# A hybrid decoder layer on eight cores: order of the first unit, reload of unit 2's weights, order at the last unit and size of the last output pieces

## The chip, the cores and the metric

The kernel runs on the 8 cores of one Trainium2 chip, each core with its own batch row of 4096 positions; nothing is exchanged between them. The time is device microseconds of the slowest core, as the median of several runs.

## What is computed

For x of shape (8, 4096, 1024) in float32, cut to what matters:

```python
xn = rms_norm(x, ln_g)
proj = einsum('bsd,de->bse', xn, w_in)          # w_in: 1024 x 6144
b_gate, c_gate, x_conv, g_conv, x_lru, g_lru = split(proj, 6)
y_conv = b_gate * causal_conv_w3(c_gate * x_conv)
y_conv = rms_norm_per_head(y_conv, 8 heads) * conv_out_g * silu(g_conv)
u = causal_conv_w4(x_lru) + lru_conv_b
r, i = sigmoid(u @ w_a + b_a), sigmoid(u @ w_i + b_i)   # 16 blocks of 64 x 64
a = exp(8 * r * log_sigmoid(lam))
h_t = a_t * h_(t-1) + sqrt(1 - a_t ** 2) * i_t * u_t
y_lru = rms_norm_per_head(h, 16 heads) * lru_out_g * silu(g_lru)
out = rms_norm(x + concat(y_conv, y_lru) @ w_out, final_g)
```

## The kernel before

Channels lie on the 128 partitions and positions run along the free axis. A macro tile has 1024 positions, and for each of the four the kernel goes through 8 blocks of 128 channels: 32 units `u`. A unit makes six projections, named by kind: X (input of the recurrence), XC, CC and BB (the convolution's input and its two gates), GL and GC (the silu paths). Each is done in two halves of 512 positions, with 8 matmuls over the 1024 inputs per half (`proj`), into the PSUM banks 0 to 3 in turn. The order of the twelve halves is a table: `ORDER0` for unit 0, `ORDER1` for units 1 to 8, `ORDER` for the others. A half may be written once the bank's last content has been read, so the table also says for whose reader a projection waits.

Behind some of the projections TensorE does the block-diagonal gates (`gate`, R and I, two halves each, which need `cast_u` of VectorE behind the three taps `tap_u`), and for the unit before the sums of squares per head (`norm_conv`, `norm_lru`). From unit 9 on each unit also carries one output tile of 128 positions: 16 matmuls of 512 columns for each half (`out_half`), added to x (`add_out`), then the final norm. Gates, norms, output halves and the transpositions of the start share banks 4 to 7 in the order of a list, `aux`; a use waits until the use four places before it has been read (`aux_free`). Behind unit 31 (`u == NU`, 32) TensorE does half 0 of output tile 23, 14 of the 16 chunks of tile 24 half 0 ("early"), the norms of unit 31, half 1 of tile 23, then the early chunks of the other halves of tiles 24 and 25, their last two chunks, and the tiles 26 to 31.

The order of work on each engine is written out by hand, in `pe_program`, `act_program`, `dve_program`, `pool_program` and `sp_program`; every engine goes through its own list in order and waits on semaphores.

Start: 8 token tiles of 128 positions come by SP's queue. For each, ScalarE takes the sum of squares (`square_row`) and the root as exp(-0.5 ln) (`rstd_in`), VectorE scales (`mk_xn`), TensorE transposes (`transposes`), and VectorE or ScalarE copies the bank out (`put_xT`; `copy_xT` for tiles 4 and 5). X of unit 0 is made tile by tile (`proj_first`, 8 matmuls of 128 columns). Later tiles use a pow on GpSimd (`pow_in`) in place of ScalarE's root, with `stat_in` of VectorE ahead of it. Unit 0's weights of five kinds come as float32 on SP's queue and VectorE casts them (`cast_first`); all others are cast by the transfer itself on GpSimd's queue: unit 0's BB and unit 1 kind by kind (`cast_kind`), each later unit whole, behind the last projection of the unit two before it (`cast_w`), as there are two weight buffers.

End: the last tile's second half is added, its squares summed on ScalarE, the root is taken, and then ScalarE scales columns 0 to 511 and VectorE 512 to 1023 of a product with final_g that was made ahead (`end_act`, `end_dve`, `end_product`), each with its own transfer.

## Time and profile before

| | us |
|---|---|
| median of 3 runs | 967.53 |
| the runs | 966.51, 967.53, 998.17 |
| profiled execution, its own time | 966.73 |
| its span, slowest core (5) | 965.6 |
| spans of the 8 cores | 963.1 to 965.6 |

| engine, core 5 | busy us | share |
|---|---|---|
| TensorE matmul | 945.4 | 98% |
| ScalarE | 821.2 | 85% |
| VectorE | 790.8 | 82% |
| GpSimd | 151.9 | 16% |

The span goes from the first to the last instruction of a core. Busy time is the union of an engine's instructions; matmuls overlap, so 3056 of them with a mean of 380 ns were busy 682.6 us. Idle time ahead of an instruction stands in brackets, with what ended it. The granted clock is TensorE's, as a share of 2.4 GHz.

### The profile page before, as it was taken

The page shows a single profiled execution, that of the slowest core. Times are in us where ns is not written, and L with a number is a line of the kernel's source. Part 1 is how long each engine was busy: PE and PEld are TensorE (multiplying, and loading weights), DVE is VectorE, ACT ScalarE, POOL GpSimd, SP SyncE. Part 2 cuts the span into 40 slices and gives each one's busy share as a digit, 9 for nine tenths or more (in the row PEclk, how much of TensorE's full clock was granted, in tenths as well). Part 3 has the DMA queues.
Part 4 walks back from the last instruction along what each step waited for, and adds up shares of the span by engine and source line. Part 5 has one row for each costly group of instructions (what it writes and reads, how often), then busy time and mean ns, then how long its engine had stood idle before and what let it go on. Part 6 is the DMA issues. An engine that isn't in the chain of part 4 may idle for free.

```text
span 965.6 us, 16923 instructions; the slowest of 8 cores (963.1 to 965.6 us)
## 1 busy us (share of the span) xinstructions
PE 945.4 (98%) x4656; PEld 420.3 (44%) x4656; DVE 790.8 (82%) x849; ACT 821.2 (85%) x1173; POOL 151.9 (16%) x274
## 2 busy tenths in 40 slices
PE   5999999999999999999999999999999999999997
PEld 3544444444444444444444444444444444444443
DVE  4799999998888888888888898888787787788544
ACT  5799999999988988988988988988888988888522
POOL 1222222221111112221112211111000001100000
PEclk9999999999999999999999999999999999999999
DMA  8888877787545566455566555655334555330342
GB/s 256 166 153 151 135 131 134 132 150 143 100 111 118 106 135 138 106 110 119 105 134 140 107 109 119 104 113 120 71 79 81 99 110 109 76 79 18 96 171 109
DMA packets 47467, 114.51 MB, mean 119 GB/s; under 512 B 28177, under 2 KB 28305, under 8 KB 43538
## 3 DMA queue, kind: packets, MB, share of 16 engines
q0 software_dynamic: 6624, 53.48, 34.8%
q1 hardware_dynamic: 40322, 59.59, 22.0%
q8 instruction: 42, 0.69, 0.3%
q14 instruction: 47, 0.39, 0.1%
q10 hardware_dynamic: 432, 0.37, 0.1%
HBM read 143.83 MB, written 16.78 MB: 166 GB/s over the span
## 4 chain that ended last, share of the span: by engine, by line
PE 94%; ACT 2%; DMA 1%; DVE 1%; issue 1%; SPq 0%; POOL 0%; ACTq 0%; DVEq 0%; POOLq 0%
PE ps L465 67%; PE ps L575 22%; PE ps L512 1%; DMA Y<-x 1%; PE ps L524 1%; PE ps L515 1%; PE ps L540 1%; ACT cS L691 0%; PE ps L544 0%; SPq L267 0%; PE ps L529 0%; DVE l L1059 0%; POOL sti L362 0%; ACT xnT L704 0%; PE ps L478 0%
## 5 line engine op out<-in xcount | busy, mean ns | idle before, releaser
L465 PE MATMUL ps<-xnT,wbuf 128*128 128x512 bf16 x3056 | 682.6, 380 | 0.8 <-ACT l L724 0.5
L465 PEld LDWEIGHTS ps<-xnT,wbuf 128*128 128x128 bf16 x3056 | 295.3, 98 | 370.0 <-issue 22.6
L575 PE MATMUL ps<-wout,Y 128*128 128x512 bf16 x1024 | 230.5, 381 | 0.3 <-ACT cA L813 0.3
L575 PEld LDWEIGHTS ps<-wout,Y 128*128 128x128 bf16 x1024 | 100.5, 98 | 122.4 <-issue 2.9
L967 DVE SCALAR_TENSOR_TENSOR l<-l,PAR,l 128x1024 f32<-128x1024 f32 x96 | 123.2, 1283 | 11.9 <-ACT l L724 3.0
L1002 DVE SCALAR_TENSOR_TENSOR cB<-cA,PAR,cB 128x1024 f32<-128x1024 f32 x64 | 82.1, 1283 | 6.6 <-POOL cA L389 3.4
L367 POOL TENSOR_TENSOR sto<-sto,mhalf 128x1 f32<-128x1 f32 x31 | 30.5, 984 | 356.1 <-DVE sto L1077 356.1
L1105 DVE TENSOR_TENSOR xr<-ps,xr 128x512 f32<-128x512 f32 x56 | 38.3, 687 | 52.7 <-PE ps L575 52.7
L1059 DVE TENSOR_TENSOR_SCAN l<-l,HS 128x1024 f32<-128x1024 f32 x32 | 75.2, 2351 | 7.5 <-DVE l L1051 7.5
L746 ACT ACTIVATE cSG<-ps 128x512 f32<-128x512 f32 x64 | 37.8, 591 | 34.1 <-PE ps L465 33.8
L1045 DVE SCALAR_TENSOR_TENSOR l<-l,l 128x1024 f32<-128x1024 f32 x32 | 39.2, 1224 | 31.1 <-ACT l L761 31.1
L813 ACT ACTIVATE cA<-ps,epsb 128x512 f32<-128x512 f32 x64 | 40.5, 687 | 16.3 <-PE ps L524 16.3
L753 ACT ACTIVATE l<-ps,PAR 128x512 f32<-128x512 f32 x64 | 44.6, 698 | 8.9 <-PE ps L512 6.9
L691 ACT ACTIVATE cS<-xin 128x1024 bf16<-128x1024 f32 x28 | 30.4, 1084 | 24.0 <-DVE xin L1105 24.0
L691 ACT ACTIVATE cS<-xr 128x1024 bf16<-128x1024 f32 x27 | 28.5, 1057 | 25.9 <-DVE xr L1105 25.9
L362 POOL TENSOR_TENSOR sti<-sti,mhalf 128x1 f32<-128x1 f32 x24 | 28.7, 1198 | 118.9 <-DVE sti L1071 118.9
L400 POOL COPY HS<-l 128x1 f32<-128x1 f32 x32 | 19.7, 615 | 174.1 <-DVE l L1059 174.1
L724 ACT ACTIVATE l<-ps,PAR 128x512 f32<-128x512 f32 x64 | 46.5, 783 | 0.0
L1051 DVE TENSOR_TENSOR l<-l 128x1024 f32<-128x1024 f32 x32 | 39.2, 1226 | 8.2 <-ACT l L773 7.5
L1008 DVE TENSOR_TENSOR cB<-ps,cB 128x512 f32<-128x512 f32 x64 | 41.2, 686 | 3.2
L740 ACT ACT_TABLE_LOAD x32 | 41.1, 1283 | 1.9 <-PE ps L465 1.4
L988 DVE TENSOR_TENSOR cA<-ps,cB 128x512 f32<-128x512 f32 x64 | 41.8, 684 | 1.0 <-PE ps L465 0.9
(104 smaller groups left out, 1143.0 us busy)
## 6 DMA issues: line engine op xcount, KB each, us to landing
wbuf<-w_in_r POOLq DMA_DIRECT2D x30, 1536.0 KB, 14.6
xin<-x SPq DMA_DIRECT2D x28, 512.0 KB, 5.3
xr<-x SPq DMA_DIRECT2D x28, 512.0 KB, 14.1
out<-xr SPq DMA_DIRECT2D x27, 512.0 KB, 2.7
Y<-x SPq DMA_DIRECT2D x8, 512.0 KB, 11.4
wout<-w_out_r POOLq DMA_DIRECT2D x8, 512.0 KB, 15.7
l<-w_in_r SPq DMA_DIRECT2D x4, 512.0 KB, 13.8
out<-xin SPq DMA_DIRECT2D x4, 512.0 KB, 2.7
```

The costliest lines, as they stand in the source:

```text
L465: last = h.matmul(b, lhsT=wbuf[s][:, kk, k, :], rhs=xnT[m % 2][:, k, half(i)], start=(k == 0), stop=(k == NK - 1))
L575: last = h.matmul(bank[b], lhsT=y_block(m, t, c), rhs=wout[:, c, half(i)], start=(c == 0), stop=(c == 15))
L691: h.activation(out=junk, in_=buf, func=AF.Square, accum_out=acc[:, 0:1]).then_inc(a_SQ, 1)
L724: h.activation(out=l2[u % 2][:, half(i)], in_=pbank(u, "X", i), func=AF.Identity, scale=PW(j, P_LW + 3), bias=PW(j, P_LB)).then_inc(a_U, 1)
L740: h.activation(out=l5[u % 2][:, half(i)], in_=pbank(u, "GL", i), func=AF.Silu).then_inc(a_SL, 1)
L753: h.activation(out=l3[:, half(i)], in_=bank[abank("R", n)], func=AF.Tanh, scale=0.5, bias=PW(u % 8, P_BAH)).then_inc(a_TR, 1)
L813: h.activation(out=cA[:, half(i)], in_=bank[abank("NC", n)], func=AF.Ln, scale=1.0 / 128, bias=epsb[:]).then_inc(a_LC, 1)
L967: h.scalar_tensor_tensor(out=b[:], in0=l1[:, 3 - k:TS + 3 - k], scalar=PW(j, P_LW + 3 - k), in1=b[:], op0=ALU.mult, op1=ALU.add).then_inc( ...
L988: h.tensor_tensor(out=cA[:, 2 + i * H:2 + (i + 1) * H], in0=pbank(u, "CC", i), in1=cB[:, half(i)], op=ALU.mult).then_inc(v_CX, 1)
L1002: h.scalar_tensor_tensor(out=cB[:], in0=cA[:, 2 - k:TS + 2 - k], scalar=PW(j, P_CW + 2 - k), in1=cB[:], op0=ALU.mult, op1=ALU.add).then_in ...
L1008: h.tensor_tensor(out=cB[:, half(i)], in0=pbank(u, "BB", i), in1=cB[:, half(i)], op=ALU.mult).then_inc(v_Y, 1)
L1059: h.tensor_tensor_scan(out=l2[u % 2][:], data0=l3[:], data1=l4[:], initial=HS[:, j:j + 1], op0=ALU.mult, op1=ALU.add).then_inc(v_H, 1)
```

## The change

Unit 0: CC moves ahead of the gates and GL, GC behind them (`ORDER0`, `pe_program`); XC half 0 is projected ahead of the transposition of tile 4; 8, 12 and 6 small matmuls whose result nobody reads are put in (`keep_warm`). The roots of tiles 5 and 6 go from ScalarE to VectorE and GpSimd; ScalarE copies tiles 5 and 6 and casts GL, VectorE copies tile 4. ScalarE copies half 1 of X ahead of the first silu, and the silus and squares are set anew among the tanh; VectorE copies the exchanged gate weights, makes i times u and scales tile 8 later. Unit 2's weights come kind by kind, each once unit 0's two halves of that kind are done (`cast_second`). Behind unit 31 half 1 of output tile 23 comes ahead of tile 24's early chunks and of the norms. The last half of the last tile is made and added in two quarters of 256 columns, and ScalarE scales 384 columns at the end, VectorE 640. Cut to its core:

```diff
@@ -28,12 +29,16 @@
 ORDER0 = (("X", 0), ("XC", 0), ("GL", 0), ("X", 1), ("GC", 0), ("XC", 1),
-          ("GL", 1), ("GC", 1), ("CC", 0), ("CC", 1), ("BB", 0), ("BB", 1))
+          ("CC", 0), ("CC", 1), ("GL", 1), ("GC", 1), ("BB", 0), ("BB", 1))
...
 FIRST = ("X", "XC", "GL", "GC", "CC")
+CAST_BY_DVE = ("X", "XC", "GC", "CC")
+ROOT_BY_ACT = (0, 1, 2, 3, 4, 7)
...
@@ -166,19 +172,27 @@
-        if g in (4, 5):
-            return a_XT, g - 3
-        return v_XT, g + 1 if g < 4 else g - 1
+        if g in (5, 6):
+            return a_XT, g - 4
+        return v_XT, g + 1 if g < 5 else g - 1
+    def pow_at(g):
+        return g - 4 if g < 8 else g - 5
...
     def w_ready(u, kind):
-        if u == 0 and kind in FIRST:
-            return v_W, FIRST.index(kind) + 1
+        if u == 0 and kind == "GL":
+            return a_W, 1
+        if u == 0 and kind in CAST_BY_DVE:
+            return v_W, CAST_BY_DVE.index(kind) + 1
         if u < 2:
             return d_wk[u][KINDS.index(kind)], 16
-        return d_w[u % 2], 16 * (u // 2)
+        if u == 2:
+            return d_w2[KINDS.index(kind)], 16
+        return d_w[u % 2], 16 * (u // 2 - (u % 2 == 0))
@@ -208,11 +222,13 @@
             aux.append(("O", 2 * out_of(u)))
+        if u == NU:
+            aux.append(("O", 2 * out_of(u) + 1))
         if 1 <= u <= NU:
...
             aux += [("NL", 2 * u - 2), ("NL", 2 * u - 1)]
-        if out_of(u) is not None:
+        if out_of(u) is not None and u != NU:
             aux.append(("O", 2 * out_of(u) + 1))
@@ -333,7 +349,7 @@
         h.wait_ge(v_end, 1)
-        h.dma_start(out=out_d[LAST * 128:, H:], in_=last_p[:, H:]).then_inc(d_end, 16)
+        h.dma_start(out=out_d[LAST * 128:, CUT:], in_=last_p[:, CUT:]).then_inc(d_end, 16)
         for g in range(NG - 4, LAST):
@@ -344,8 +360,15 @@
+    def cast_second(h, kind):
+        k = KINDS.index(kind)
+        h.wait_ge(e_proj[kind], 2)
+        h.dma_start(out=wbuf[0][:, k, :, :].rearrange("p k e -> p (k e)"),
+                    in_=win_d[2, :, k * 1024:(k + 1) * 1024]).then_inc(d_w2[k], 16)
     def cast_w(h, u):
-        if not 2 <= u < NU:
+        if not 2 < u < NU:
             return
...
@@ -412,6 +435,8 @@
         halo_a(h, 0)
+        pow_in(h, 5)
+        pow_in(h, 6)
         h.wait_ge(d_ws[FIRST.index("GL")], 16)
@@ -420,10 +445,22 @@
                 halo_x(h, u)
+            if u == 0:
+                cast_second(h, "X")
+                save_x(h, u)
+                cast_second(h, "XC")
+                cast_second(h, "CC")
+                pow_in(h, 8)
+                save_a(h, u)
+                cast_second(h, "GL")
+                cast_second(h, "GC")
+                cast_second(h, "BB")
+                pow_in(h, 9)
+                load_wout(h, u)
+                save_h(h, u)
+                continue
             if u < NU:
                 save_x(h, u)
-            if u == 0:
-                pow_in(h, 8)
             if out_of(u) is not None and out_of(u) != LAST:
...
@@ -480,6 +517,11 @@
+    def keep_warm(h, n):
+        for _ in range(n):
+            h.matmul(bank[2][:, 0:128], lhsT=idb[:], rhs=idb[:], start=True, stop=True)
     def aux_free(h, kind, k):
@@ -575,6 +617,19 @@
             last.then_inc(e_O, 1)
+    def out_quarter(h, q):
+        m, t = divmod(LAST, 8)
+        if q == 2:
+            b = aux_free(h, "O", 2 * LAST + 1)
+        else:
+            b = abank("O", 2 * LAST - 2)
+            h.wait_ge(v_O, 2 * LAST - 1)
+        for c in range(16):
+            last = h.matmul(bank[b][:, 0:256], lhsT=y_block(m, t, c), rhs=wout[:, c, q * 256:(q + 1) * 256],
+                            start=(c == 0), stop=(c == 15))
+        last.then_inc(e_O, 1)
@@ -613,12 +668,15 @@
             if u == 0:
+                proj(h, u, 1)
                 transposes(h, 4)
-                proj(h, u, 1)
+                keep_warm(h, 8)
                 transposes(h, 5)
+                proj_first(h, 4)
+                keep_warm(h, 12)
+                proj_first(h, 5)
                 transposes(h, 6)
-                proj_first(h, 4)
-                proj_first(h, 5)
+                keep_warm(h, 6)
                 transposes(h, 7)
@@ -636,6 +694,7 @@
             if u == NU:
+                out_half(h, out_of(u), 1)
                 out_half(h, NG - 8, 0, "early")
@@ -646,7 +705,10 @@
                 proj(h, u, 4)
-            if out_of(u) is not None and out_of(u) not in (NG - 8, NG - 7):
+            if out_of(u) == LAST:
+                out_quarter(h, 2)
+                out_quarter(h, 3)
+            elif out_of(u) is not None and u != NU and out_of(u) not in (NG - 8, NG - 7):
                 out_half(h, out_of(u), 1)
@@ -655,16 +717,14 @@
                     proj(h, u, 7)
-                    proj(h, u, 8)
-                    proj(h, u, 9)
                 gate(h, u, 0, 0)
...
                     proj(h, u, 7)
-                    proj(h, u, 8)
-                    proj(h, u, 9)
+                proj(h, u, 8)
+                proj(h, u, 9)
                 proj(h, u, 10)
...
@@ -837,16 +897,21 @@
         h.wait_ge(v_O, 2 * LAST + 2)
-        h.activation(out=junk[:, half(1)], in_=last_x[:, half(1)], func=AF.Square, accum_out=st[:, 1:2]).then_inc(a_last, 1)
+        h.activation(out=junk[:, 512:768], in_=last_x[:, 512:768], func=AF.Square, accum_out=st[:, 1:2]).then_inc(a_last, 1)
         h.wait_ge(a_last, 3)
-        h.activation(out=st[:, 0:1], in_=st[:, 1:2], func=AF.Ln, scale=1.0 / D, bias=st[:, 3:4]).then_inc(a_last, 1)
+        h.activation(out=st[:, 0:1], in_=st[:, 1:2], func=AF.Identity, scale=1.0 / D, bias=st[:, 3:4]).then_inc(a_last, 1)
+        h.wait_ge(v_O, 2 * LAST + 3)
         h.wait_ge(a_last, 4)
-        h.activation(out=st[:, 2:3], in_=st[:, 0:1], func=AF.Exp, scale=-0.5).then_inc(a_last, 1)
+        h.activation(out=junk[:, 768:], in_=last_x[:, 768:], func=AF.Square, accum_out=st[:, 1:2]).then_inc(a_last, 1)
         h.wait_ge(a_last, 5)
+        h.activation(out=st[:, 3:4], in_=st[:, 1:2], func=AF.Ln, scale=1.0 / D, bias=st[:, 0:1]).then_inc(a_last, 1)
+        h.wait_ge(a_last, 6)
+        h.activation(out=st[:, 2:3], in_=st[:, 3:4], func=AF.Exp, scale=-0.5).then_inc(a_last, 1)
+        h.wait_ge(a_last, 7)
         h.wait_ge(v_last, 1)
-        h.activation(out=last_p[:, half(0)], in_=last_p[:, half(0)], func=AF.Copy, scale=st[:, 2:3]).then_inc(a_end, 1)
+        h.activation(out=last_p[:, 0:CUT], in_=last_p[:, 0:CUT], func=AF.Copy, scale=st[:, 2:3]).then_inc(a_end, 1)
         h.wait_ge(a_end, 1)
-        h.dma_start(out=out_d[LAST * 128:, 0:H], in_=last_p[:, half(0)]).then_inc(d_end, 16)
+        h.dma_start(out=out_d[LAST * 128:, 0:CUT], in_=last_p[:, 0:CUT]).then_inc(d_end, 16)
@@ -857,14 +922,18 @@
             square_row(h, "in", g)
-            rstd_in(h, g)
+            if g in ROOT_BY_ACT:
+                rstd_in(h, g)
             if g == 0:
...
                 h.activation(out=PAR[:, :, P_C], in_=PAR[:, :, P_C], func=AF.Ln, bias=oneb[:]).then_inc(a_par, 1)
-        copy_xT(h, 4)
         copy_xT(h, 5)
+        h.wait_ge(d_ws[FIRST.index("GL")], 16)
+        h.activation(out=wbuf[0][:, KINDS.index("GL"), :, :].rearrange("p k e -> p (k e)"), in_=w_stage["GL"][:],
+                     func=AF.Copy).then_inc(a_W, 1)
+        copy_xT(h, 6)
         h.wait_ge(v_par, 3)
@@ -898,19 +967,19 @@
                 copy_xc(h, u, 0)
-                silu_l(h, u, 0)
                 copy_x(h, u, 1)
                 tap_x(h, u, 1)
+                silu_l(h, u, 0)
                 silu_c(h, u, 0)
                 copy_xc(h, u, 1)
-                silu_l(h, u, 1)
-                silu_c(h, u, 1)
                 square_row(h, "in", 8)
                 tanh_r(h, u, 1)
+                silu_l(h, u, 1)
                 tanh_i(h, u, 0)
                 square_row(h, "in", 9)
+                silu_c(h, u, 1)
                 mult(h, u)
@@ -1080,10 +1149,10 @@
         s = g % 8
-        if g < 8:
-            h.wait_ge(a_RI, g + 1)
+        if g in ROOT_BY_ACT:
+            h.wait_ge(a_RI, ROOT_BY_ACT.index(g) + 1)
         else:
-            h.wait_ge(p_PI, g - 7)
+            h.wait_ge(p_PI, pow_at(g))
         if g >= 2:
@@ -1113,18 +1182,24 @@
-    def end_product(h, i):
-        buf, sr, so, n = xr_of(LAST - 3)
-        h.wait_ge(so, 16 * n)
-        h.wait_ge(v_O, 2 * LAST + i + 1)
-        h.tensor_tensor(out=last_p[:, half(i)], in0=last_x[:, half(i)], in1=fgb[:, half(i)], op=ALU.mult).then_inc(v_last, 1)
+    def add_quarter(h, q):
+        b = abank("O", 2 * LAST + 1 if q == 2 else 2 * LAST - 2)
+        cols = slice(q * 256, (q + 1) * 256)
+        h.wait_ge(e_O, 2 * LAST + q)
+        h.tensor_tensor(out=last_x[:, cols], in0=bank[b][:, 0:256], in1=last_x[:, cols], op=ALU.add).then_inc(v_O, 1)
+    def end_product(h, cols, n):
+        buf, sr, so, k = xr_of(LAST - 3)
+        h.wait_ge(so, 16 * k)
+        h.wait_ge(v_O, 2 * LAST + n)
+        h.tensor_tensor(out=last_p[:, cols], in0=last_x[:, cols], in1=fgb[:, cols], op=ALU.mult).then_inc(v_last, 1)
     def end_dve(h):
-        end_product(h, 1)
-        h.wait_ge(v_last, 2)
-        h.wait_ge(a_last, 5)
-        h.tensor_scalar(out=last_p[:, half(1)], in0=last_p[:, half(1)], scalar1=st_o[LAST % 2][:, 2:3], scalar2=None,
+        end_product(h, slice(768, 1024), 3)
+        h.wait_ge(v_last, 3)
+        h.wait_ge(a_last, 7)
+        h.tensor_scalar(out=last_p[:, CUT:], in0=last_p[:, CUT:], scalar1=st_o[LAST % 2][:, 2:3], scalar2=None,
                         op0=ALU.mult).then_inc(v_end, 1)
@@ -1165,11 +1240,13 @@
         put_xT(h, 3)
-        for g in (4, 5, 6):
-            mk_xn(h, g)
-        cast_first(h, "GL")
+        mk_xn(h, 4)
+        stat_in(h, 5)
+        mk_xn(h, 5)
+        stat_in(h, 6)
+        put_xT(h, 4)
+        mk_xn(h, 6)
         mk_xn(h, 7)
-        put_xT(h, 6)
         put_xT(h, 7)
@@ -1203,18 +1280,18 @@
                 cast_u(h, u)
-                spread_exchanged(h)
                 mul_c(h, u, 0)
...
                 tap_c(h, u, 1)
-                mk_xn(h, 8)
                 tap_c(h, u, 2)
-                iu(h, u)
-                stat_in(h, 9)
+                spread_exchanged(h)
                 mul_b(h, u, 0)
                 mul_b(h, u, 1)
+                iu(h, u)
+                mk_xn(h, 8)
+                stat_in(h, 9)
                 drive(h, u)
@@ -1222,6 +1299,8 @@
                 add_out(h, out_of(u), 0)
+            if u == NU:
+                add_out(h, out_of(u), 1)
             if 1 <= u <= NU:
@@ -1232,8 +1311,11 @@
             if out_of(u) == LAST:
-                end_product(h, 0)
-            if out_of(u) is not None:
+                end_product(h, half(0), 1)
+                add_quarter(h, 2)
+                end_product(h, slice(512, 768), 2)
+                add_quarter(h, 3)
+            elif out_of(u) is not None and u != NU:
                 add_out(h, out_of(u), 1)
```

## Rows read from the trace of the kernel before

**Rows 1.** Spans and mean granted clock of two of the cores.

```profile
core 5: 965.6 us, clock 0.996
...
core 7: 964.5 us, clock 0.999
```

**Rows 2.** TensorE in order of time, core 5: start, duration, line, work, idle before.

```profile
22.07 0.84 PE L551 MATMUL ps<-idb,xn 128*128 128x128 bf16 x8 [1.27 <-DVE xn L1092]
22.70 3.37 PE L465 MATMUL ps<-xnT,wbuf 128*128 128x512 bf16 x8
...
28.50 0.61 PE L551 MATMUL ps<-idb,xn 128*128 128x128 bf16 x8
28.94 1.89 PE L465 MATMUL ps<-xnT,wbuf 128*128 128x512 bf16 x8
...
31.56 10.52 PE L465 MATMUL ps<-xnT,wbuf 128*128 128x512 bf16 x48
...
50.23 3.61 PE L465 MATMUL ps<-xnT,wbuf 128*128 128x512 bf16 x16 [0.37 <-DVE cB L1008]
...
54.75 1.89 PE L465 MATMUL ps<-xnT,wbuf 128*128 128x512 bf16 x8 [0.48 <-ACT l L724]
```

**Rows 3.** VectorE in order of time, core 5, start of the kernel.

```profile
34.13 4.06 DVE L967 SCALAR_TENSOR_TENSOR l<-l,PAR,l 128x1024 f32<-128x1024 f32 x3 [3.03 <-ACT l L724]
...
39.01 0.69 DVE L975 CAST lUH<-l 128x1024 bf16<-128x1024 f32 x1
```

**Rows 4.** ScalarE in order of time, core 5, start of the kernel.

```profile
23.73 0.29 ACT L697 ACTIVATE sti<-sti,epsb 128x1 f32<-128x1 f32 x1
...
24.25 1.06 ACT L691 ACTIVATE cS<-Y 128x1024 bf16<-128x1024 f32 x1
...
30.91 1.28 ACT L740 ACT_TABLE_LOAD   x1 [1.36 <-PE ps L465]
...
32.70 0.59 ACT L712 ACTIVATE l<-ps 128x512 f32<-128x512 f32 x1
...
45.87 1.28 ACT L769 ACT_TABLE_LOAD   x1
```

**Rows 5.** GpSimd in order of time, core 5, start of the kernel.

```profile
25.85 3.82 POOL L344 DMA_DIRECT2D wbuf<-w_in_r  x7
...
44.03 1.60 POOL L362 TENSOR_TENSOR sti<-sti,mhalf 128x1 f32<-128x1 f32 x1 [10.36 <-DVE sti L1071]
49.62 0.55 POOL L362 TENSOR_TENSOR sti<-sti,mhalf 128x1 f32<-128x1 f32 x1 [4.00 <-DVE sti L1071]
```

**Rows 6.** TensorE in order of time, last 75 us: core 5, and the last row core 7.

```profile
893.02 6.64 PE L575 MATMUL ps<-wout,Y 128*128 128x512 bf16 x30
900.18 0.64 PE L524 MATMUL ps<-cFO,ones 64*64 64x512 bf16 x4 [0.52 <-DVE cFO L1014]
...
901.68 0.40 PE L540 MATMUL ps<-lUH,ones 64*64 64x512 bf16 x2 [0.63 <-ACT lUH L803]
902.39 57.53 PE L575 MATMUL ps<-wout,Y 128*128 128x512 bf16 x258 [0.31 <-ACT cA L813]
...
902.66 55.84 PE L575 MATMUL ps<-wout,Y 128*128 128x512 bf16 x258 [0.31 <-ACT cA L813]
```

**Rows 7.** Busy us per stretch, core 5: TensorE, weights, VectorE, ScalarE, GpSimd; clock, DMA share, GB/s.

```profile
902.30:906.00 3.70, 3.61 (x10) 1.38 (x11) 0.60 (x1) 3.52 (x5) 0.00 (x0) 0.58 0.00 0
```

**Rows 8.** All engines in order of time, core 5, behind the last matmul.

```profile
960.03 0.69 DVE L1105 TENSOR_TENSOR xr<-ps,xr 128x512 f32<-128x512 f32 x1 [1.12 <-PE ps L575]
960.81 0.63 ACT L840 ACTIVATE cS<-xr 128x512 bf16<-128x512 f32 x1 [1.45 <-DVE xr L1105]
...
962.32 0.49 DVE L1127 TENSOR_SCALAR xin<-xin,sto 128x512 f32<-128x512 f32 x1 [0.81 <-ACT sto L844]
962.37 0.72 ACT L847 ACTIVATE xin<-xin,sto 128x512 f32<-128x512 f32 x1
```

**Rows 9.** The tile wbuf between 24 and 75 us, core 5: its transfers, issue to landing.

```profile
DMA to landing us min/median/max: 10.2/13.5/16.1
```

More of the change, by code:

```diff
@@ L21 @@
 PC = 18
+CUT = 384
 LN_HALF = math.log(0.5)
@@ L138, in build_program @@
     d_ws = [sem("d_ws" + k) for k in FIRST]
-    v_W = sem("v_W")
+    v_W, a_W = sem("v_W"), sem("a_W")
     d_wk = [[sem("d_wk%d%s" % (u, k)) for k in KINDS] for u in range(2)]
+    d_w2 = [sem("d_w2" + k) for k in KINDS]
     d_wo = [sem("d_wo%d" % i) for i in range(8)]
@@ L360, in pow_in @@
         s = g % 8
-        h.wait_ge(v_IS, g - 7)
+        h.wait_ge(v_IS, pow_at(g))
         h.tensor_tensor(out=st_i[s][:, 2:3], in0=st_i[s][:, 1:2], in1=mhalf[:], op=ALU.pow).then_inc(p_PI, 1)
@@ L446, in proj @@
         if kind == "X" and m == 0:
-            h.wait_ge(*xt_done(5))
+            h.wait_ge(*xt_done(6))
             h.wait_ge(*xt_done(7))
@@ L698, in rstd_in @@
                      bias=epsb[:]).then_inc(a_LI, 1)
-        h.wait_ge(a_LI, g + 1)
+        h.wait_ge(a_LI, ROOT_BY_ACT.index(g) + 1)
         h.activation(out=st_i[s][:, 2:3], in_=st_i[s][:, 1:2], func=AF.Exp, scale=-0.5).then_inc(a_RI, 1)
```

## The prediction

> **What bounds the kernel now.** I read the span of every core first. They lie within 2.5 us of each other, and the slowest, core 5, has both the longest span and one of the lowest mean clocks [rows 1]. Then I read TensorE's order of time over the first 75 us [rows 2] and over the last 75 us [rows 6]. The reader should look there only at the brackets with idle time and at how long a run of equal matmuls takes. A run of 48 matmuls of 512 columns takes 10.52 us with the drain of the last, so one costs about 0.216 us, and one of 128 columns about 0.055 us. Between 60 and 900 us the view of what TensorE waits for has no row at all: the middle is matmuls end to end, and the change moves nothing into or out of it. What can be won lies in four places: the start up to the first long run at 31.56 us, two brackets of 0.37 and 0.48 us behind it [rows 2], three brackets of 0.52, 0.63 and 0.31 us where the last unit ends [rows 6], and the chain behind the last matmul, from 959.92 us (902.39 + 57.53) to 965.6 us [rows 1, 6, 8]. A fifth is the granted clock: in core 5 the projection XC of half 0 took 3.37 us where GL of half 0 took 1.89 us [rows 2], and the last run of 258 matmuls took 57.53 us where core 7 needed 55.84 us [rows 6]. The clock was 0.58 of 2.4 GHz just behind the brackets at 900 to 902 us [rows 7], that is, mostly at its 1.2 GHz level. This dip cost core 5 1.69 us that core 7 did not pay.
>
> **The change, part by part.**
>
> The start. T(g) is the transposition of token tile g, XL(g) its first projection. Before, TensorE is through with XL(3) at about 20.7 us and waits 1.27 us for T(4), until 22.07 us [rows 2]. Now XC of half 0 goes into that hole: 8 matmuls, 1.73 us, to 22.4 us. T(4) follows (its operand is ready by 22.07 us), then 8 fillers of 0.055 us each, to 23.3 us. XC stays ahead of all this at no price, as the hole covers it.
>
> VectorE and ScalarE set the rest. ScalarE needs 24.25 - 23.73 = 0.52 us for the two small activations behind a row's squares [rows 4]. The change takes them away for tiles 5 and 6, so the squares of tile 7 could start 1.0 us earlier, at 23.2 us. In their place stand a statistic on VectorE (128 values, which I estimate at 0.15 us) and a pow on GpSimd. GpSimd's pow took 0.55 us in one case and 1.60 us in another, where VectorE was inside a 1.28 us instruction with two SBUF inputs [rows 5]. For tile 5 VectorE has nothing to do while it waits, so I take 0.55: statistic to 22.0, pow 22.15 to 22.7, product 22.8 to 24.1 us, which is where it was before. For tile 6 a PSUM copy, 0.69 us by the cast of its size [rows 3], lies beside the pow, so I take about 0.8 (bounds 0.55 and 1.60): statistic at 24.1, pow done about 25.1, product 25.2 to 26.45 us, which is later than before. Tile 7's product follows directly, 26.4 to 27.7 us; T(7) can issue at 27.85 instead of 28.50 us [rows 2]. TensorE meanwhile: T(5) 24.25, XL(4) 24.9, 12 fillers to 26.0, XL(5) at 26.45 (ScalarE's copy, an estimate of 1.0 us by its square of the same size at 1.06 us [rows 4], behind tile 7's root at 25.3), T(6) 26.9, 6 fillers, T(7) 27.85. The fillers cost nothing, as each run stands in front of an operand that is later than the filler's end; without that cover all 26 cost 26 x 0.055 = 1.4 us. ScalarE's new cast of the GL weights (bounds 0.69 us, VectorE's copy, and 1.06 us, ScalarE's square of the same size [rows 4]; I take 1.06) ends at 27.5 us, before GL's matmuls at 28.3. GL 1.73 us and XL(6), XL(7) 0.89 us put the first long run at 30.9 to 31.0 us: **0.6 us earlier** than 31.56. With both pows at 1.60 us it would be 1.2 us later instead (rival two).
>
> The first unit's order. CC moves ahead of the gates, so TensorE reaches them after 32 matmuls, 6.9 us, instead of 48, 10.36 us [rows 2]. Call the start of the long run X. The gates need VectorE's cast, which ended at 39.01 + 0.69 = 39.70 us, X + 8.14 by that of before [rows 2, 3], so as things stood TensorE would wait 1.2 us and more. But the taps in front of it started late because ScalarE loaded a table and took one silu before it copied half 1 of X: 30.91 to 32.7 us [rows 4]. The change puts these behind. Taps can then start about X + 1.6 (ScalarE's copy and tap of half 1 took the 1.4 us up to 34.13 us, from 32.7, and half 1 is done at X + 0.17), instead of X + 2.57 [rows 3]. The cast ends at X + 7.2, gates at X + 7.35: a new wait of 0.4 us. The exchanged copy of the gate weights (0.9 us) no longer delays VectorE's products with BB, and ScalarE reaches its second table load at about X + 13.6 instead of X + 14.3 [rows 4]. Products with BB end 15.9 us after X; XC of unit 1 needs them at X + 18.5, so the 0.37 bracket goes. CC of unit 1 waits for ScalarE's tap, earlier by 0.7 us, so the 0.48 bracket goes nearly whole. Balance 0.85 - 0.42, **0.4 us**.
>
> Unit 2's weights. One transfer behind BB becomes six behind each kind. No bracket at unit 2 waits for weights now, so the price is nothing and the gain too. GpSimd's queue now holds, in front of pow(8) and the halo saves, waits for X, XC and CC of unit 0, and for GL, GC and BB in front of pow(9) and unit 1's halo. CC is done at X + 7 and tile 8's statistic comes at X + 9.2; BB is done at X + 15, tile 9's statistic at X + 18. Neither wait is the later one. The product for tile 8 moves 2.7 us back, and with it the load of tile 10: ScalarE takes its squares only when unit 1 is well under way; I cost this at nothing, and at up to 2.7 us should the load prove late.
>
> The last unit. The other half of output tile 23, 16 matmuls or 3.45 us, moves in front of the norms. Before, TensorE came to the norms 30 matmuls behind 893.02 us, and now it comes 46 behind, at 893.02 + 9.93 = 902.95 us, when the folded squares (wait over at 900.18) and the squares of the recurrence (wait over at 901.68) are there [rows 6]. 0.52, 0.63 and 0.31 us go; but the next matmuls reuse the bank of the first norm, whose logarithm on ScalarE can begin at 903.4 us and takes about 0.7 us (a square of 512 columns: 0.63 [rows 8]), and TensorE is ready at 903.8: about 0.35 us stays. **1.1 us.** The final products that the last two chunks of tiles 24 and 25 need let TensorE go without a bracket before, at 902.39 + 3.45 + 42 x 0.216 = 914.9 us; TensorE now wants them at 903.8 + 0.35 + 9.07 = 913.2 us, 1.7 us earlier, but VectorE also makes them earlier, as the add for half 1 of tile 23, whose matmuls began only at 902.39 us, no longer stands ahead of them.
>
> The last tile. Quarters of 256 columns in place of the last half: 32 matmuls, same columns, 16 more instructions, which I cost at 0.04 us. Behind the last one stood an add of 0.69, a square of 0.63, two small ones, a copy of 0.72 to 963.09 us, and 2.5 us of issue and transfer to 965.6 us [rows 8]. Add and square are halved, the copy is cut to three quarters. ScalarE's square of 1024 columns takes 1.06 us and that of 512 takes 0.63 [rows 4, 8], so half the size saves 0.43 to 512 columns and would save 0.21 more to 256. Likewise add 0.27 and copy 0.11: together 0.6. Bounds: nothing, and half of everything, 0.35 + 0.32 + 0.18 = 0.85. Less 0.04, **0.55 us**. VectorE's part grows from 512 to 640 columns, but ended at 962.81 us, 0.28 us before ScalarE's [rows 8]; that cover shrinks to about 0.1 us.
>
> The clock. If no core meets a dip the slowest core is one like core 7, 964.5 instead of 965.6 us [rows 1]: **1.1 us**. Why fewer dips: in the start the hole of 1.27 us before T(4) is filled, and at the end the brackets that stood before the dip of core 5 shrink from 1.46 to 0.35 us. Bounds 0 and 1.7.
>
> On the start, the Trainium skill ("TensorE: Matmul & The Clock Gate", Part 4, PE-mode transpose) says that transposes don't count as activity of the array as matmuls do. By it the fillers, plain products with the identity, would be what holds the clock there; no row here tells the two kinds apart. On the pow, "SBUF — State Buffer", Who interferes with whom, has an exclusive lock between VectorE and GpSimd for an operation of VectorE with two SBUF inputs; the 1.60 us beside the 1.28 us instruction agrees. By that rule tile 6's pow beside a copy out of PSUM is the doubtful one, and the long case is rival two.
>
> **Sum.** 0.6 + 0.4 + 1.1 + 0.55 + 1.1 = 3.75 us. The profiled execution took 966.73 us, so 963.0 us for such a one. The median of the three runs is 967.53 us, 0.8 us above it. Forecast: 967.53 - 3.75, rounded, 963.8 us.
>
> **Rivals.**
>
> One: the dips stay. A hole of about 1.0 us before T(5) is left in the start, and one dip that falls on the slowest core costs 1.7 us: 965.5 us. For it: core 5 met its dip after brackets of under 1.5 us in sum. Against it: core 7 passed through the same brackets without one. Chance 0.2.
>
> Two: the roots by way of GpSimd come late. Both pows at 1.60 us move tile 7's product by 2 us more, the long run begins at 32.8 instead of 31.0 us: 965.6 us. For it: the 1.60 us row. Against: VectorE is idle beside the first. Chance 0.15.
>
> Three, the other side: unit 2's weights in the same queue slow unit 1's. Seven transfers are issued from 25.85 us [rows 5], and the unit's weights took 10.2 to 16.1 us to land [rows 9]; unit 1's first kind is in use at X + 15, about 46 us. So it must land 4 us later than the slowest to be felt, and 7.8 us later to make the kernel slower. At twice the 16.1 us the first would land at 25.85 + 32.2 = 58 us, TensorE would stand still for 12 us from 46 us on, and 967.53 + 12 - 3.75 gives 975.8 us. For it: the DMA engines are busy to 40 us. Against it: the new transfers queue behind the old ones. Chance 0.02.
>
> **How the numbers follow.** Forecast 0.6, rivals 0.2, 0.15 and 0.02; 0.03 for more than I count, when ScalarE's earlier end of unit 0 frees more, at 961.5 us. The range runs from 961.8 (0.35 and 0.4 us if the two new waits don't come, 0.3 more at the last tile, 0.6 more for the clock, 0.25 for a pow of 0.55: 1.9 us below 963.8) to 966.4 us (one dip and half of rival two). 2% of this time, 19 us, is about what a measurement can tell from no change, and no case reaches it except a worse form of the third: faster 0.01, same 0.98, slower 0.01.
>
> **What would show it.** The first run of 32 matmuls starts near 31.0 us; one bracket before the gates of about 0.4 us, none before XC of unit 1; at the last unit one bracket of about 0.35 us; 5.1 us from the last matmul's end to the span's end; no slice of a low clock behind 22 us. I am wrong if a wait on weights or on a tile's landing stands at unit 1 or 2, or if the long run starts later than 31.6 us.

## Result and profile after

The changed kernel takes 970.8 us against 967.38 us before, medians of 12 executions each; the ratio is 1.0043, with a 95% interval from 1.0028 to 1.0059. It is slower by 0.4% where I forecast 0.4% faster, and the time lies above my range of 961.8 to 966.4 us. Executions in which one die runs slow are left out of every ratio and of every median from here on: without them the medians are 970.74 and 967.07 us, and e9 has only two others.

The spans of the cores, which lay within 2.5 us of each other before [rows 1], now lie 8 us apart:

```profile
core 2: 969.8 us, clock 0.996
...
core 7: 961.9 us, clock 0.999
```

Core 7 is what I forecast, core 2 is what counts. What TensorE waited for in core 2, per line in us, times, longest:

```profile
PE ps L593 <- DVE xn L1161: 7.6, 3, 4.1
PE ps L502 <- ACT l L800: 6.4, 1, 6.4
PE ps L638 <- DMA fgb<-ln_g: 2.7, 1, 2.7
PE ps L617 <- ACT cA L873: 0.8, 1, 0.8
```

The second row is new. Line 502 is a projection, line 800 ScalarE's silu of GL. TensorE in order of time, the rows that answer to [rows 2, 6]:

```profile
30.21 7.19 PE L502 MATMUL ps<-xnT,wbuf 128*128 128x512 bf16 x32
37.63 1.52 PE L557 MATMUL ps<-lUH,gw 128*128 128x512 bf16 x4 [0.22 <-DVE lUH L1044]
38.99 13.97 PE L502 MATMUL ps<-xnT,wbuf 128*128 128x512 bf16 x64
52.80 0.59 PE L571 MATMUL ps<-cY,ones 128*128 128x512 bf16 x2
...
69.77 5.63 PE L502 MATMUL ps<-xnT,wbuf 128*128 128x512 bf16 x13 [6.38 <-ACT l L800]
...
910.63 0.41 PE L566 MATMUL ps<-cFO,ones 64*64 64x512 bf16 x4
910.87 0.39 PE L582 MATMUL ps<-lUH,ones 64*64 64x512 bf16 x4
912.02 48.94 PE L617 MATMUL ps<-wout,Y 128*128 128x512 bf16 x226 [0.77 <-ACT cA L873]
```

In core 2 the long run starts at 30.21 us instead of 31.43 us, and the brackets of 0.37 and 0.48 us are gone, as are those ahead of the norms. But in unit 1 TensorE stands still for 6.38 us. ScalarE, one step further back, and SP's queue, which issued what ScalarE waits for:

```profile
58.10 0.74 ACT L883 ACTIVATE l<-ps,epsb 128x512 f32<-128x512 f32 x1
65.62 1.06 ACT L751 ACTIVATE cS<-xin 128x1024 bf16<-128x1024 f32 x1 [6.78 <-DMA xin<-x]
```

```profile
49.34 1.49 SPq L295 DMA_TRANSPOSE xnT<-xn  x1
50.94 0.51 SPq L283 DMA_DIRECT2D xin<-x  x1
```

```profile
DMA to landing us min/median/max: 14.5/14.5/14.5
```

The last row is the load of x tile 10 in core 2. ScalarE stands in its own list before the squares of tile 10, with silus of unit 1 behind them, and a projection needs the bank that a silu reads. The transposition of tile 8, issued ahead of that load in the same queue, took 13.1 us here. Over the 8 cores this load took 8.7 to 14.5 us from issue to landing, where the kernel before had 4.0 to 5.7 us; ScalarE waited 0.8 to 6.8 us for it and TensorE 0.4 to 6.4 us. The wait has a second price, here in the busy us per stretch of core 2 (columns as in [rows 7]): behind the wait TensorE goes on at half the clock.

```profile
66.00:70.00 4.00, 0.23 (x1) 0.14 (x2) 3.11 (x4) 3.97 (x6) 2.39 (x2) 0.80 0.08 16
70.00:74.00 4.00, 4.00 (x11) 1.34 (x10) 3.15 (x4) 3.48 (x7) 0.71 (x1) 0.50 0.83 183
```

Core 2 comes to the last unit's norms 7.91 us behind core 7 (910.63 and 902.72 us), though it began the long run 0.56 us earlier. Of the 8.47 us that it lost on the way, 5.96 us is the difference of the waits, so the clock took 2.5 us.

The end of core 2, which answers to [rows 8]:

```profile
964.56 0.42 DVE L1189 TENSOR_TENSOR xr<-ps,xr 128x256 f32<-128x256 f32 x1 [0.30 <-PE ps L630]
...
965.14 0.42 ACT L905 ACTIVATE cS<-xr 128x256 bf16<-128x256 f32 x1 [0.42 <-DVE xr L1189]
...
966.48 0.61 ACT L912 ACTIVATE xin<-xin,sto 128x384 f32<-128x384 f32 x1
```

### The profile page after: what moved, and what is told of

Its sections match the earlier page's. It is cut to its first block, busy times and chain, and to the rows that moved or that the text cites. A ratio compares the mean times of both kernels' runs of the same rounds, so it can differ in the third digit from the quotient of the medians.

```text
span 969.8 us, 17029 instructions; the slowest of 8 cores (961.9 to 969.8 us)
## 1 busy us (share of the span) xinstructions
PE 945.9 (98%) x4698; PEld 422.3 (44%) x4698; DVE 790.9 (82%) x852; ACT 822.2 (85%) x1173; POOL 157.8 (16%) x281
## 4 chain that ended last, share of the span: by engine, by line
PE 93%; DMA 3%; DVE 1%; issue 1%; ACT 1%; SPq 1%; POOL 0%; DVEq 0%; ACTq 0%; POOLq 0%
PE ps L502 66%; PE ps L617 22%; DMA xin<-x 1%; DMA Y<-x 1%; PE ps L554 1%; PE ps L566 1%; PE ps L557 1%; PE ps L582 1%; DVE xn L1161 0%; PE ps L630 0%; PE ps L586 0%; PE ps L571 0%; DVE l L1036 0%; SPq L283 0%; SPq L295 0%
## 5 line engine op out<-in xcount | busy, mean ns | idle before, releaser
L617 PE MATMUL ps<-wout,Y 128*128 128x512 bf16 x1008 | 225.4, 379 | 0.8 <-ACT cA L873 0.8
L385 POOL TENSOR_TENSOR sti<-sti,mhalf 128x1 f32<-128x1 f32 x26 | 30.7, 1182 | 133.4 <-DVE sti L1140 133.4
L1101 DVE SCALAR_TENSOR_TENSOR Y<-cSG,PAR,cA 128x1024 bf16<-128x1024 f32 x32 | 40.8, 1276 | 2.8 <-ACT cA L878 2.8
```

The source lines that it names most:

```text
L617: last = h.matmul(bank[b], lhsT=y_block(m, t, c), rhs=wout[:, c, half(i)], start=(c == 0), stop=(c == 15))
L1101: h.scalar_tensor_tensor(out=y_of(m, 0, j), in0=tiles8(cSG[u % 2][:]), scalar=PW(j, P_CG), in1=tiles8(cA[:, 0:TS]), op0=ALU.mult, op1=ALU. ...
```

## Experiments

Theory A: unit 2's weights, in core 2 issued from 30.9 to 46.6 us and the last landed at 56.6 us, slow the transposition of tile 8, which SP issues at 49 us, and the load of tile 10 that stands behind it in the same queue. Rival B: the load is late because VectorE scales tile 8 later, so that it is issued 2.2 to 3.9 us later, core for core. Rival C: the six transfers alone do it, whenever and wherever the load is issued. Each time below is a median, and each ratio is to the kernel before, measured beside the run.

**e1_whole**: the changed kernel with the weights whole again; the other five calls of `cast_second`, one behind each kind, go too.

```diff
-                cast_second(h, "X")
...
                 save_x(h, u)
                 pow_in(h, 8)
+                pow_in(h, 9)
                 save_a(h, u)
+                cast_w(h, 2)
```

> The changed kernel, but unit 2's weights come in one transfer again, behind BB and behind pow(9) in GpSimd's queue, as in the kernel before. Theory A (the load of x tile 10 is issued 2.3 us later and meets unit 2's six transfers in the DMA engines): the load is still issued at about 51 us, lands within 4 to 6 us, ScalarE doesn't wait for it, TensorE has no wait on the silu in unit 1, and the slowest core has a span of 961 to 962.5 us: time 962 to 964 us. Rival B (the later issue alone does it): it lands as late as in the changed kernel, and the time stays at 968 us or more.

963.04 us, ratio 0.9964 (0.9951 to 0.9978). The load is issued at 50.1 to 51.2 us, within 1 us of the changed kernel's 50.9 to 52.1 us, and lands 4.2 to 5.8 us later. Nothing waits for it, and rival B falls. Three cores wait 0.4 to 0.7 us for unit 2's weights instead. The whole transfer isn't harmless either: issued at 53.6 us in core 2, it lies beside the transposition of tile 9 from 64 us on, which takes 7.0 to 9.7 us on the eight cores. There nothing is late by it.

**e2_load_first**: kinds kept, load ahead of the transposition.

```diff
-            transpose_x(h, u + 8)
-            load_x(h, u + 10)
+            if u == 0:
+                load_x(h, u + 10)
+                transpose_x(h, u + 8)
...
```

> The changed kernel, but SP issues the load of x tile 10 ahead of the transposition of tile 8, both still behind the scaling of tile 8. Theory A with the transposition's small packets as a part of the queue: the load is issued about 1.6 us earlier, near 49.4 us, is no longer behind the transposition, lands by 56 to 58 us and the wait goes: 962 to 965 us. If unit 2's weights alone make the queue: it lands 8 us or more behind its issue, ScalarE still waits on some cores by 2 to 4 us, and the time is 966 to 969 us.

962.82 us, ratio 0.9956 (0.9939 to 0.9974). The load now takes 4.9 to 10.1 us, the transposition 5.7 to 15.8 us. So the place in the queue makes up about half of the load's delay. The second outcome I had written down is wrong in its size: with 10 us the load is just there when ScalarE comes, and the largest wait seen is 0.7 us.

**e3_tile8_early**: kinds kept, tile 8 scaled early.

```diff
                 tap_c(h, u, 1)
+                mk_xn(h, 8)
                 tap_c(h, u, 2)
...
                 iu(h, u)
-                mk_xn(h, 8)
```

> The changed kernel, but VectorE scales tile 8 between the second and third tap of the convolution, as before, so that the transposition and the load of tile 10 are issued some 5 us earlier (about 45 us), while unit 2's weights still come by kinds. Theory A: it still takes 9 to 14 us to land, but that is by 54 to 59 us, ahead of ScalarE's squares; the wait is under 1 us on every core and the time 962 to 965 us. Rival C (the six transfers alone do it, however early the load is issued): it lands at 62 us or later on some cores and the time stays above 967 us.

969.47 us, ratio 1.0028 (1.0017 to 1.0039). This is against my expectation from theory A, and what I had written for rival C came in: seven of eight loads land at 62 us or later, and the time is above 967 us. SP in core 0, and what ScalarE waited for there:

```profile
42.70 2.06 SPq L295 DMA_TRANSPOSE xnT<-xn  x1
44.86 0.51 SPq L283 DMA_DIRECT2D xin<-x  x1
```

```profile
ACT cS L751 <- DMA xin<-x: 4.7, 1, 4.7
```

The transposition took 18.9 us and the load behind it 18.4 us. They landed at 61.6 and 63.3 us, where in the changed kernel the same core has 60.3 and 63.5 us. Issued earlier, the transposition only met more of the weights. So the late issue is no part of the cause; that the load suffers by standing behind a slow transposition is shown by e2, and only for about half of it.

**e4_kinds_only**: the kernel before with the kinds alone (`cast_second` in the order X, XC, GL, GC, CC, BB).

> The kernel before, with unit 2's weights by kinds as the only edit. Theory A (both parts are needed): the load is issued at about 48.6 us beside the transfers of the kinds, lands 8 to 12 us later, by 57 to 60.5 us, and ScalarE needs it at 60.3 us: no wait or under 1.5 us on some cores, 967 to 969 us. Rival C (the kinds alone): waits of 3 us and more as in the changed kernel, 970 us and more. Rival B (the late issue alone): lands within 6 us, 967 us.

966.86 us, ratio 1.0007 (0.9995 to 1.002). Transposition 5.4 to 7.4 us and load 5.1 to 7.6 us on six cores, but 9.3 and 12.0 us, and 11.5 and 12.4 us, on the other two: mostly late by less than the room there was before ScalarE at 60 us. Core 5 waits, ScalarE 0.8 us and TensorE 0.4 us. In one of ten executions the time was 971.71 us, with one core at 970.7 us. So the kinds alone are enough to lengthen both, in the old order too, but here seldom past that room; of rival C that much stands. This run is milder than the changed kernel in one more way: the BB transfer stands behind both pows and goes out at 51.6 us in core 2, 3 us behind the transposition, instead of 46.6 us.

The DMA queues of the same stretch, 50 to 60 us in core 2, show the slowing in the packets. The changed kernel, then e1_whole (queue, kind: packets, MB, share of 16 engines):

```profile
q1 hardware_dynamic: 1065, 0.37, 110.6%
q0 software_dynamic: 275, 0.52, 30.1%
```

```profile
q0 software_dynamic: 48, 0.59, 43.3%
q1 hardware_dynamic: 1200, 0.79, 40.3%
```

q1 is SP's and carries the transposition and the load, q0 the casting transfers, of which the load of w_out is one. 1065 packets of q1 took 1.106 x 16 x 10 us, or 0.166 us each, against 0.403 x 16 x 10 / 1200 = 0.054 us. The bytes of q0 are about the same in both, but in e1 they begin at 53.6 us, when the transposition has landed. In the changed kernel the slowing doesn't end with them. Its core 2 from 56 to 58 us:

```profile
q1 hardware_dynamic: 112, 0.03, 130.7%
q0 software_dynamic: 6, 0.02, 5.4%
```

Six packets of q0 are left, and those of q1 take 1.307 x 16 x 2 / 112 = 0.37 us each, more than from 50 to 52 us (0.11 us by the same sum), when q0 still moved 0.30 MB. That the weights by kinds bring the slowing about is shown by e1; how they do it is not.

**e5_no_fillers**: e1_whole without the three `keep_warm` calls.

> The kernel with unit 2's weights whole again (e1_whole), without the 26 small filler matmuls. If the fillers hold TensorE's clock at 2.4 GHz in the start: on some cores a stretch near 1.2 GHz comes back between 20 and 32 us, as on five of the eight cores of the kernel before, and the slowest core is 0.5 to 1.7 us longer: 964 to 965 us. If projection XC in the hole before tile 4 is enough: no such stretch and the same 963.4 us. If the fillers cost time, 962.5 us.

964.23 us, ratio 0.9982 (0.997 to 0.9995), so 1.2 us above e1_whole. One of its nine executions took 969.21 us, with one core at 968.2 us; no trace shows why, so whether the fault can come back with the weights whole stays open. A stretch at the lower clock is back on three of eight cores. TensorE's busy us, granted clock, DMA share and GB/s in core 4, first e5_no_fillers, then e1_whole:

```profile
26.00:28.00 2.00, 1.64 (x16) 0.50 0.97 340
28.00:30.00 2.00, 2.00 (x16) 0.65 1.09 305
```

```profile
26.00:28.00 2.00, 2.00 (x32) 1.00 0.97 336
28.00:30.00 2.00, 2.00 (x19) 1.00 1.08 307
```

**e6_tail**: the kernel before with the last unit's order and the quarters alone.

> The kernel before with only the last unit's order and the last tile's quarters changed. My sum gave 1.1 + 0.55 us here; from the changed kernel's profile, where a wait of 0.77 us stands behind the norms instead of my 0.35, it is 0.7 + 0.35 = 1.0 us, and on a core with a dip of the clock behind the norms up to 1.7 us more: 964.5 to 965.8 us.

964.46 us, ratio 0.9975 (0.9966 to 0.9984): 2.0 us below the kernel before, more than the 1.0 us I expected of its two terms. The profiles say what the terms are. From the start of the long run to the end of the last matmul every core of this run takes 925.31 us, and every core of the kernel before but core 5 takes 926.67 us, both to within 0.02 us: 1.36 us, without any help of the clock. From there to the span's end it is 5.44 us in the mean instead of 5.81 us. That makes 1.7 us; the clock behind the norms, which cost core 5 its 1.69 us, fits the rest, but isn't shown to be it. In the old order of the last unit 4 of 32 profiled cores (the kernel before, e4, e7, e9) took 57.53 us for the last 258 matmuls, in the new order none of 80 lost the clock there.

**e7_start**: e1_whole with the end as in the kernel before.

> The kernel before with only the start and the first unit's order changed (unit 2's weights whole, the end as before). My sum gave 0.6 + 0.4 us and 1.1 us for the clock; the first long run should begin at 30.2 to 31.3 us on all cores and no wait stand before CC of unit 1: 964.5 to 965.5 us. If the start gains nothing: 966.7 us.

965.74 us, ratio 0.9995 (0.9985 to 1.0004): nothing that can be told, though its first long run begins 29.8 to 31.1 us after the start instead of 30.6 to 32.2 us. Its slowest core, 4, shows where that went:

```profile
69.67 5.56 PE L492 MATMUL ps<-xnT,wbuf 128*128 128x512 bf16 x25 [0.64 <-DMA wbuf<-w_in_r]
```

```profile
902.04 57.53 PE L607 MATMUL ps<-wout,Y 128*128 128x512 bf16 x258 [0.31 <-ACT cA L846]
```

Unit 2's X now waits for the whole transfer, 0.4 to 0.8 us on four cores, a wait that the kernel before did not have; and the clock fell at the end on two cores. The long run begins 0.9 us earlier in the mean of the eight cores (30.39 and 31.31 us), and a core without that wait gains 0.2 us more from there to the last unit's norms (868.4 us instead of 868.6 us). So most of an earlier start can be lost in waits further on.

**e8_whole_load_first**: e1_whole with e2's edit.

> Unit 2's weights whole again and the load of x tile 10 ahead of the transposition of tile 8. If the wait for that load was all that the kinds cost, nothing is left to gain by the second edit, as the load lands at 55 to 57 us already in e1_whole: 963 to 963.5 us, and the kinds with the load first (e2) are no better than this.

963.45 us, ratio 0.9967 (0.9953 to 0.9981). The second edit brings nothing without the kinds, and e2, with them, is 0.6 us better in the median; the intervals overlap. A core here waits 1.0 us for unit 2's weights, none does in e2. That wait is what the kinds take away.

**e9_fillers_only**: the kernel before with `keep_warm(h, 18)` ahead of tile 4's transposition and `keep_warm(h, 8)` ahead of its projection.

> The kernel before with 26 small filler matmuls as the only edit, 18 ahead of the transposition of tile 4 and 8 ahead of the first projection of tile 4. Without fillers 11 of 24 cores profiled had a stretch near 1.2 GHz in the start, with them 0 of 32. If the fillers alone do this: 0 of 8 cores, and the slowest core's first long run starts at 31.8 us at the latest instead of 32.15 us, which takes up to 0.5 us off the time: 966.2 to 966.7 us. If it was the moved projection: 3 to 5 cores still dip, 966.6 us.

No core of eight lost the clock in the start. The time is inconclusive: 965.97 and 966.96 us in its two executions, against 966.42 us. Over all profiled cores: without fillers (the kernel before, e4, e5, e6) 13 of 32 had such a stretch between 19 and 33 us, with them 1 of 80, core 5 of e12. All but one of the ten kernels with fillers have the new start too; what the fillers do by themselves is read from e5 against e1 (3 of 8 and 0 of 8) and from this run against the three with the old start (0 of 8 and 10 of 24).

**e10_split_early**: e2 with 4 of tile 24's early chunks behind the norms ("early1" is the first 10, "early2" the last 4).

```diff
-                out_half(h, NG - 8, 0, "early")
+                out_half(h, NG - 8, 0, "early1")
...
+                out_half(h, NG - 8, 0, "early2")
```

> The kernel with unit 2's weights by kinds and the load of tile 10 ahead of the transposition (e2_load_first), and 4 of the 14 early chunks of output tile 24 behind the last unit's norms instead of ahead of them. They write a bank that waits for nobody, 0.86 us of work beside ScalarE's logarithm. If the 0.77 us wait is that for the logarithm: it goes, TensorE reaches the norms at 902.1 instead of 903 us and the squares are there; 0.7 us less than e2_load_first's 962.8: about 962.1 us. If TensorE then waits for the squares of the recurrence instead, 962.6 us.

962.33 us, but the ratio is 0.9979 (0.9948 to 1.0011), as two of its nine executions took 971.86 and 972.5 us and the other seven 961.8 to 962.8. The bracket behind the norms is gone (core 0), and where nothing waits for tile 10 the stretch from the start of the long run to the last matmul's end is 0.84 us shorter than in e2 (924.22 and 925.06 us):

```profile
900.07 0.41 PE L570 MATMUL ps<-cFO,ones 64*64 64x512 bf16 x4
900.31 0.39 PE L586 MATMUL ps<-lUH,ones 64*64 64x512 bf16 x4
900.63 49.82 PE L622 MATMUL ps<-wout,Y 128*128 128x512 bf16 x226
```

The profiled execution was one of the long ones, by its core 4:

```profile
PE ps L506 <- ACT l L807: 8.7, 2, 6.8
```

The transposition of tile 8 took 21.3 us there, SP could not issue the next one before it, and tile 11's load, behind that, went out at 72.8 us. Putting the load of tile 10 ahead of the transposition hides the fault most times and doesn't mend it.

**e11_whole_split**: e10 with the weights whole.

> Everything of the changed kernel but unit 2's weights in one transfer behind pow(9), the load of tile 10 ahead of the transposition of tile 8, and 4 of the early chunks behind the last unit's norms. With the kinds (e10_split_early) 2 of 10 executions took 972 us, as the transposition of tile 8 was slow in them. If the kinds are the cause of that, none of these does, and the time is 963.6 (e8_whole_load_first) less 0.7 us for the wait behind the norms: 962.6 to 963.2 us. If the transposition can be slow without them, executions near 972 us stay.

962.25 us, ratio 0.9956 (0.9942 to 0.9971), transposition 4.5 to 7.2 us, none of its four executions above 962.61 us. Two cores of the profile waited 0.7 us for unit 2's weights.

**e12_x_early**: e11 with unit 2's X early and the other five kinds in one transfer (`cast_rest`).

```diff
+                cast_second(h, "X")
                 save_x(h, u)
                 pow_in(h, 8)
                 pow_in(h, 9)
                 save_a(h, u)
-                cast_w(h, 2)
+                cast_rest(h)
```

> As e11_whole_split, but unit 2's weights of kind X come early, behind unit 0's X, and the other five kinds in one transfer where the whole one stood. X of unit 2 waited 0.4 to 1.0 us for the whole transfer on some cores; that wait goes. If one kind of 0.5 MB is through the DMA engines before the transposition at 49 us: no wait for tile 10, no execution near 972 us, 962.0 to 962.6 us. If a single kind is enough to slow the transposition: 964 us and more in some executions.

961.98 us, ratio 0.9955 (0.994 to 0.9969), all five executions 961.74 to 962.83 us. The transposition takes 4.4 to 5.0 us, the load 3.8 to 4.3 us, and TensorE's waits in the slowest core, 5, are those of the start alone:

```profile
PE ps L599 <- DVE xn L1170: 7.6, 4, 4.1
PE ps L645 <- DMA fgb<-ln_g: 2.6, 1, 2.6
PE ps L521 <- DVE xnT L1175: 0.5, 1, 0.5
PE ps L563 <- DVE lUH L1053: 0.2, 1, 0.2
```

It has the lowest median, 4.7 us below the kernel before and 8.8 us below the changed one; it can't be told from e11 by the intervals. Core 5 is also the one core with fillers whose clock fell in the start, to 0.50 from 25 to 27 us.

## Why the prediction was wrong

**Unit 2's weights: the step that failed.** I wrote "the price is nothing and the gain too", and of tile 10's load that I cost it "at nothing, and at up to 2.7 us should the load prove late". I moved the issue by 2.7 us and kept the time from issue to landing as it was. That time went from 4.0 to 5.7 us to 8.7 to 14.5 us. The transfers that I had put "behind each kind" are in flight until 56.6 us in core 2, through the very stretch from 44 to 48 us in which the DMA engines had been idle. Taken away, they give back 7.7 us of the median (e1). The prediction's own sign of being wrong, a wait on a tile's landing at unit 1, is what came. Rival three named the right cause, these transfers, with the wrong victim: I watched unit 1's weights, for which TensorE never waited, and not the transposition and the load behind it. The profile before had the number to ask about: a transposition of 3.1 to 3.9 us with nothing of q0 beside it.

**The gain of the kinds** was mis-stated as well, as I took it from a kernel with the old start. Once the start is earlier, unit 2 waits up to 1.0 us for a whole transfer on some cores (e1, e7, e8, e11), and with X early on none (e12).

**The start** held: 30.21 to 31.28 us on the eight cores, 30.83 us in the mean, for 30.9 to 31.0 us forecast; the kernel before has 30.62 to 32.15 us, 31.31 us in the mean. Rival two did not come: both pows took 0.55 us on all eight cores, in core 2 the second one at 23.80 us beside VectorE's copy out of PSUM (0.68 us from 23.57 us). **The first unit's order** was mis-sized: the wait ahead of the gates is 0.22 us and not 0.4, but the four gates then take 38.99 - 37.63 = 1.36 us where four took 42.79 - 41.92 = 0.87 us in the kernel before's trace, so 0.1 us is left of my 0.4 by this sum, and 0.2 us by e7.

**The last unit** brought more than my 1.1 us, though the wait behind the norms is 0.77 us and not 0.35: e6 has 1.36 us, with the price of the 16 more instructions of the quarters already in it. I had counted the brackets alone, which by these waits would give 1.46 - 0.77 = 0.7 us. The norms themselves also take less when they stand together: 0.6 us for all four pairs, where before they and the waits among them took 902.39 - 900.18 = 2.21 us, 0.94 us of it waits. The prediction had this in its own times, 902.39 + 3.45 = 905.84 us before against 903.8 + 0.35 = 904.15 us after, and left it out of the sum. e10 shows that the wait of 0.77 us was for the logarithm. **The last tile**: 969.8 - 964.46 = 5.34 us in the slowest core instead of 5.68, so 0.34 us and not 0.55; in the mean of the eight cores 5.37 instead of 5.81 us. Add, square and copy came out as forecast, 0.42, 0.42 and 0.61 us, but from the copy's end to the end of the span it is 2.7 us where it was 2.5.

**The clock** was right in direction: no dip in the start or behind the norms on any core of the changed kernel. What I left out is that a long wait brings its own: the four cores with the longest waits, 3.5 to 6.4 us, ran at the lower level behind it; core 4, with 3.4 us, and the three with less did not. The length of the wait doesn't decide it alone: in e3 a core with 2.7 us lost the clock and one with 3.6 us kept it.

**The sum** comes out with the fault taken away: e1 is 3.66 us below the kernel before, for 3.75 us forecast. That is luck in part. The start gives 0.98 us there (30.33 us in the mean), the first unit's order 0.2, the last unit 1.36 and the last tile 0.4, together 2.9 us, and up to 0.7 us goes to the new wait at unit 2. What is left for the clock, about 0.7 us or more, is a remainder and not a measurement.

## What to carry over

When a transfer is moved into a stretch in which the DMA engines were idle, list what else is in flight there and recompute its landing, the small-packet transfers and whatever stands behind them in their queue first; a duration measured with nothing beside it is about the least to expect. If eight equal cores suddenly lie 8 us apart, look for a wait that is decided by a landing time. A part that only shortens the start must be tried with the waits further on that it uncovers, as e7 shows, where a gain of about 1 us went in part into a new wait at unit 2 and a lost clock at the end.

## What was not expected of the hardware

The transposition of tile 8 by DMA took 3.1 to 3.9 us with no casting transfer beside it (the kernel before, e1) and 5.4 to 21.3 us with the casting transfers by kinds (the changed kernel, e2, e3, e4, e10); its queue's packets took 0.166 us instead of 0.054 us. Issuing it earlier into that traffic made it longer (e3). Why a packet takes three times as long stays open, all the more as it goes on when q0 is nearly quiet. I didn't try another order of the six transfers, and no run moved the load of w_out, in core 2 issued at 51.1 us into q0, by itself.

26 matmuls of 128 columns, 1.4 us of work, went with fewer losses of TensorE's clock in the start: 13 of 32 cores without them, 1 of 80 with them. The Trainium skill's page "TensorE: Matmul & The Clock Gate", Part 4, has transposes not count as activity as matmuls do. The runs fit that, but no run put transpositions in the fillers' place, so that part of it wasn't tried.
